# Expert stage of a decoder layer: fetched rows dealt unevenly, the last gate unit stored in parts, final norms interleaved

## What was changed

The fetched rows are dealt by a new function `paced`: three in each of the first eight iterations, about 6.07 in the others, four in each of the four iterations after the last key; the turn from u rows to v rows moves from iteration 64 to 68. The last unit of `g` is stored in three transfers (keys 0 to 15, 16 to 63, 64 to 127) with a semaphore of its own for the first; readers wait for the parts that they need, and the buffers that share its room are arranged anew. VectorE's first uses wait for the tokens' rows alone (`rows_loaded`) and no longer for `yg`. The norms of the fetched tiles come three iterations later, and in the last loop the statistics of a tile, the centering of the tile before and the gain of the one before that take turns, with `mv` in two buffers.

```diff
+FIRST = 16
+LAST_UNIT = [(0, FIRST), (FIRST, 64), (64, KEYS)]
+    def store_unit(self, sp, a, u, gbuf):
+        units = DENSE // UNIT
+        t0 = u * UNIT
+        parts = [(0, KEYS)] if u < units - 1 else LAST_UNIT
+        for k, (i0, i1) in enumerate(parts):
+            done = self.g_first if u == units - 1 and k == 0 else self.g_stored[u % 2]
+            sp.dma_start(a.g[i0:i1, :, t0:t0 + UNIT].rearrange("i p t -> p i t"), gbuf[:, u % 2, i0:i1, :]).then_inc(done, 16)
+    def wait_half(self, eng, q):
+        units = DENSE // UNIT
+        stores = (units + 1 - q) // 2 + (len(LAST_UNIT) - 2 if q == (units - 1) % 2 else 0)
+        eng.wait_ge(self.g_stored[q], 16 * stores)
+        if q == (units - 1) % 2:
+            eng.wait_ge(self.g_first, 16)
...
+        def paced(e):
+            rise, fall = 3 * min(e, ROWS), 4 * max(0, min(e - KEYS, 4))
+            steady = 2 * HALF - 3 * ROWS - 4 * 4
+            return rise + fall + steady * max(0, min(e - ROWS, KEYS - ROWS)) // (KEYS - ROWS)
+        turnover = min(e for e in range(KEYS) if paced(e) >= HALF)
+        def used_before(e):
+            return HALF if e == turnover else paced(e)
+        drained = KEYS + 4
...
-                sp.dma_start(xg[:], a.x1[DENSE:T].rearrange("(b p) d -> p b d", p=P)).then_inc(const_loaded, 16)
-                ahead.room_free(sp)
+                sp.dma_start(xg[:], a.x1[DENSE:T].rearrange("(b p) d -> p b d", p=P)).then_inc(rows_loaded, 16)
+                sp.wait_ge(ahead.g_first, 16)
                 load_g(0)
                 load_g(1)
...
+                ahead.wait_half(sp, 1 - late)
                 load_v(0)
                 load_v(1)
...
                         load_u(e + 2)
+                        if e + 2 == FIRST:
+                            ahead.wait_half(sp, late)
...
-                ahead.room_free(pool)
+                ahead.wait_half(pool, 1 - late)
...
-                dve.wait_ge(const_loaded, 64)
+                dve.wait_ge(rows_loaded, 16)
                 for e in range(KEYS + ROWS):
+                    first, after = used_before(e), used_before(e + 1)
+                    middle = first + (after - first + 1) * 2 // 3
...
+                    for q in range(first, middle):
+                        use(q)
                     if e < KEYS:
-                        for q in range(e * PER, e * PER + 4):
-                            use(q)
...
                         low_u(e + 2)
+                    for q in range(middle, after):
+                        use(q)
                     if e < KEYS:
-                        for q in range(e * PER + 4, e * PER + PER):
-                            use(q)
...
-                    if 0 <= e - KEYS - 1 < GB:
+                    if 0 <= e - drained < GB:
                         dve.wait_ge(gain_loaded, 32)
-                        statistics(e - KEYS - 1)
-                        gain_of(e - KEYS - 1)
+                        statistics(e - drained)
+                        centered(e - drained)
+                        gain_of(e - drained)
                 add_slice(KEYS - 1)
-                for k in range(GB, LAST + 1):
-                    statistics(k)
-                    if k > GB:
-                        gain_of(k - 1)
-                gain_of(LAST)
+                for k in range(GB, LAST + 3):
+                    if k <= LAST:
+                        statistics(k)
+                    if GB <= k - 1 <= LAST:
+                        centered(k - 1)
+                    if GB <= k - 2 <= LAST:
+                        gain_of(k - 2)
```

More of the change, by code:

```diff
@@ L1267, in __init__ @@
         self.x_loaded, self.u_loaded, self.g_stored = s.sem("x_loaded"), s.sems("u_loaded", 2), s.sems("g_stored", 2)
+        self.g_first = s.sem("g_first")
     def load(self, sp, a):
@@ L1273, in load @@
             sp.dma_start(self.ut[:, e], a.uT[e]).then_inc(self.u_loaded[e], 16)
-    def room_free(self, eng):
+    def store_unit(self, sp, a, u, gbuf):
         units = DENSE // UNIT
-        for q in range(2):
-            eng.wait_ge(self.g_stored[q], 16 * ((units + 1 - q) // 2))
+        t0 = u * UNIT
[9 more added lines that the diff above has]
+            eng.wait_ge(self.g_first, 16)
 def spread_stage(nc, a, weights, ahead):
@@ L1361, in _ @@
                         u = at // per_unit
-                        t0 = u * UNIT
                         sp.wait_ge(unit_done, u + 1)
-                        sp.dma_start(a.g[:, :, t0:t0 + UNIT].rearrange("i p t -> p i t"), gbuf[:, u % 2]).then_inc(g_stored[u % 2], 16)
+                        ahead.store_unit(sp, a, u, gbuf)
                     for m, part in gating_after(at):
@@ L1530, in experts_stage @@
         xh, xl, ut, room = ahead.xh, ahead.xl, ahead.ut, ahead.room
-        sizes = (KT * DENSE, RING * D, 2 * ROWS * P)
-        starts = [sum(sizes[:i]) for i in range(3)]
-        yt, fetched, vt = (room[:, at:at + size] for at, size in zip(starts, sizes))
+        late = ((DENSE // UNIT) - 1) % 2
+        spans = ((late * KEYS * UNIT, KT * DENSE), ((1 - late) * KEYS * UNIT, RING * D), ((1 - late) * KEYS * UNIT + RING * D, 2 * ROWS * P))
+        yt, fetched, vt = (room[:, at:at + size] for at, size in spans)
         yt = yt.rearrange("p (k n) -> p k n", k=KT)
@@ L1545, in experts_stage @@
         ident = s.sb("ident", [P, P])
-        stats, mv, rstd = s.sb("stats", [P, 2, 6]), s.sb("mv", [P, 2]), s.sb("rstd", [P, 2])
+        stats, mv, rstd = s.sb("stats", [P, 2, 6]), s.sb("mv", [P, 2, 2]), s.sb("rstd", [P, 2])
         center, power = s.sb("center", [P, 2]), s.sb("power", [P, 1])
         ps = s.psum("ps", [P, 8, 512])
+        rows_loaded = s.sem("rows_loaded")
         x_loaded, const_loaded, place_loaded = ahead.x_loaded, s.sem("const_loaded"), s.sem("place_loaded")
@@ L1620, in _ @@
                         load_v(w + 2)
-                    if e == KEYS // 2:
+                    if e == turnover:
                         sp.wait_ge(dots_done, 1)
@@ L1624, in _ @@
                         sp.dma_start(xg[:, 1], a.ln2_b).then_inc(gain_loaded, 16)
-                    if e == KEYS:
+                    if e == drained:
                         sp.wait_ge(fetched_used, 2 * HALF)
@@ L1666, in _ @@
                         mm.then_inc(y_full, 1)
-                pe.wait_ge(const_loaded, 64)
+                pe.wait_ge(const_loaded, 48)
                 for b in range(TILES):
@@ L1719, in _ @@
                         high_v(w)
-                    if 0 <= e - KEYS - 1 < GB:
-                        standardize(e - KEYS - 1)
+                    if 0 <= e - drained < GB:
+                        standardize(e - drained)
                 for k in range(GB, LAST + 1):
@@ L1745, in _ @@
                     rows, row = row_of(k)
-                    inverse_deviation(pool, rows, mv, power, rstd[:, k % 2:k % 2 + 1], var_ready, rstd_ready, k + 1)
+                    inverse_deviation(pool, rows, mv[:, k % 2], power, rstd[:, k % 2:k % 2 + 1], var_ready, rstd_ready, k + 1)
                     if k > 0:
@@ L1785, in statistics @@
                     rows, row = row_of(k)
-                    if k >= 2:
-                        dve.wait_ge(standard, k - 1)
                     if k >= GB:
@@ L1796, in statistics, with centered @@
                     dve.drain()
-                    layer_norm_stats(dve, [row[:, 0:512], row[:, 512:1024]], rows, stats, mv, var_ready, rstd_ready, k + 1)
-                    dve.scalar_tensor_tensor(center[:rows, k % 2:k % 2 + 1], mv[:rows, 0:1], -1.0,
+                    dve.bn_stats(stats[:rows, 0, :], row[:, 0:512])
+                    dve.bn_stats(stats[:rows, 1, :], row[:, 512:1024])
+                    dve.drain()
+                    dve.bn_aggr(mv[:rows, k % 2], stats[:rows])
+                    dve.drain()
+                    dve.tensor_scalar(mv[:rows, k % 2, 1:2], mv[:rows, k % 2, 1:2], EPS, None, ALU.add).then_inc(var_ready, 1)
+                def centered(k):
+                    rows, row = row_of(k)
+                    dve.wait_ge(rstd_ready, k + 1)
+                    if k >= 2:
+                        dve.wait_ge(standard, k - 1)
+                    dve.scalar_tensor_tensor(center[:rows, k % 2:k % 2 + 1], mv[:rows, k % 2, 0:1], -1.0,
                                              rstd[:rows, k % 2:k % 2 + 1], ALU.mult, ALU.mult)
@@ L1809, in _ @@
                 low_u(1)
-                dve.wait_ge(const_loaded, 64)
+                dve.wait_ge(rows_loaded, 16)
                 for e in range(KEYS + ROWS):
-                    if e == KEYS // 2:
+                    first, after = used_before(e), used_before(e + 1)
+                    middle = first + (after - first + 1) * 2 // 3
+                    if e == turnover:
                         dve.drain().then_inc(dots_done, 1)
                     if 0 <= e - ROWS - 1 < KEYS:
+                        if e == ROWS + 1:
+                            ahead.wait_half(dve, late)
                         add_slice(e - ROWS - 1)
```

(3 more changed lines are left out.)

## The computation

```python
def peer_block(xb):                      # e: chosen experts, g: their softmax weights
    a = jax.nn.gelu(jnp.einsum('thkd,td->thk', u_tab[e], xb))
    return jnp.einsum('thk,thkd->td', (g * a), v_tab[e])

f = peer_ffn(x1, ...)
e = jax.nn.sigmoid(x1 @ wpg) * (p @ wpp)
return layer_norm(ALPHA * x1 + f + e, l2g, l2b)     # y
```

## Where the time went without the edit

| what | value |
|---|---|
| time, median of 3 runs | 3500.32 us (3495.72 to 3500.78) |
| the profiled execution: time, span | 3505.27 us, 3502.9 us |
| TensorE / VectorE / GpSimd busy, share of the span | 88% / 70% / 35% |
| one use of a fetched row on VectorE, u (L1775) and v (L1780) | 1221 ns and 1280 ns, x384 each |
| one gather on GpSimd (L1736), u and v | 1465 ns and 1315 ns, x384 each |
| gate multiply on VectorE (L1826) | 892 ns, x128 |
| TensorE busy from 1603.3 to 1687.0 us | 59.4 of 83.7 us |
| TensorE busy from 1800 to 3440 us | all |

### One profiled run, no edit

How to read it: one execution, slowest core, us unless ns; L and a number is a source line. 1 busy time by engine, 2 the same in 40 slices (tenths; PEclk the granted TensorE clock), 3 DMA queues, 4 the chain that set the end, 5 groups by cost and what they waited for, 6 DMA issues and landing times.

```text
span 3502.9 us, 52963 instructions
## 1 busy us (share of the span) xinstructions
PE 3079.2 (88%) x21424; PEld 2088.9 (60%) x21424; DVE 2453.4 (70%) x4417; ACT 820.5 (23%) x1175; POOL 1226.9 (35%) x867
## 2 busy tenths in 40 slices
PE   5799966489999637875899999999999999999995
PEld 2455565268887525553566666666666666666663
DVE  4111055238888868866888888888888888888875
ACT  3111023211221133431222222222222222222221
POOL 0000000022222000006666666666555555555533
PEclk9899977599999869987999999999999999999997
DMA  7211133556766359999999999899999988999972
GB/s 221 77 58 58 76 114 109 192 170 208 225 204 211 113 166 223 221 215 355 351 316 321 322 320 317 317 319 320 332 320 320 321 317 318 319 319 319 319 274 70
DMA packets 474271, 846.58 MB, mean 242 GB/s; under 512 B 242248, under 2 KB 270192, under 8 KB 470448
## 3 DMA queue, kind: packets, MB, share of 16 engines
q1 hardware_dynamic: 363456, 440.79, 38.3%
q0 software_dynamic: 110592, 402.70, 33.5%
HBM read 751.52 MB, written 93.19 MB: 241 GB/s over the span
## 4 chain that ended last, share of the span: by engine, by line
PE 54%; DVE 3%; DMA 2%; DVEq 2%; POOL 1%; issue 1%; ACT 0%; SPq 0%; POOLq 0%; ACTq 0%
PE experts_ps L1664 26%; PE experts_ps L1651 24%; PE spread_ps L1395 2%; POOL ahead_room L1736 1%; DVE spread_hot_r L1497 1%; DVE spread_hot_h L1500 1%; PE spread_ps L1419 1%; DVEq L1499 1%; DMA ahead_room<-in_u_rows,experts_place 1%; PE spread_ps L1420 1%; DMA scratch_g<-ahead_room 1%; PE spread_ps L1404 1%; DMA experts_yg<-scratch_base 1%; DMA spread_piece<-in_w_merge 0%; DVEq L1508 0%
## 5 line engine op out<-in xcount | busy, mean ns | idle before, releaser
L1651 PE MATMUL experts_ps<-ahead_xh,experts_uh 128*128 128x352 f16 x2048 | 644.5, 315 | 49.1 <-DVE experts_ul L1755 49.1
L1736 POOL DMA_INDIRECT ahead_room<-in_u_rows,experts_place x384 | 562.5, 1465 | 349.4 <-DVE experts_dot L1775 246.9
L1736 POOL DMA_INDIRECT ahead_room<-in_v_rows,experts_place x384 | 504.9, 1315 | 410.5 <-DVE experts_yg L1780 325.6
L1664 PE MATMUL experts_ps<-experts_hh,experts_vh 128*128 128x352 f16 x2048 | 641.0, 313 | 7.1 <-DVE experts_vl L1760 7.1
L1651 PE MATMUL experts_ps<-ahead_xl,experts_uh 128*128 128x352 f16 x2048 | 644.3, 315 | 0.0
L1651 PE MATMUL experts_ps<-ahead_xh,experts_ul 128*128 128x352 f16 x2048 | 644.1, 315 | 0.0
L1664 PE MATMUL experts_ps<-experts_hl,experts_vh 128*128 128x352 f16 x2048 | 640.9, 313 | 0.0
L1664 PE MATMUL experts_ps<-experts_hh,experts_vl 128*128 128x352 f16 x2048 | 640.8, 313 | 0.0
L1775 DVE CUSTOM_DVE_ANT_0 ahead_room<-ahead_room,experts_xg 128x1024 f32<-128x1024 f32 x384 | 450.5, 1221 | 47.1 <-DMA experts_yg<-scratch_base 34.6
L1780 DVE SCALAR_TENSOR_TENSOR experts_yg<-ahead_room,experts_hs,experts_yg 128x1024 f32<-128x1024 f32 x384 | 469.8, 1280 | 0.1
L1708 ACT ACTIVATE experts_act_a<-experts_ps 128x704 f32<-128x704 f32 x128 | 96.8, 756 | 1286.2 <-PE experts_ps L1651 1286.2
(11 more groups left out here) (248 smaller groups left out, 4397.6 us busy)
## 6 DMA issues: line engine op xcount, KB each, us to landing
finish_wq<-in_wq SPq DMA_DIRECT2D x36, 2048.0 KB, 9.7
ahead_ut<-in_uT SPq DMA_DIRECT2D x128, 512.0 KB, 7.8
ahead_room<-in_v_slices SPq DMA_DIRECT2D x128, 512.0 KB, 6.7
scratch_g<-ahead_room SPq DMA_DIRECT2D x11, 4096.0 KB
experts_g<-scratch_g SPq DMA_DIRECT2D x128, 352.0 KB, 5.8
scratch_z<-project_z SPq DMA_DIRECT2D x10, 1984.0 KB, 7.1
project_piece<-in_w_in SPq DMA_DIRECT2D x30, 512.0 KB, 4.9
mix_za<-scratch_z SPq DMA_DIRECT2D x10, 960.0 KB, 5.7
```

The costliest lines, as they stand in the source:

```text
L1651: mm = pe.matmul(ps[:, 2 * (e % 2) + c, 0:CH], w[:, e % 2, k, :], x[:, k, c * CH:(c + 1) * CH], start=k == 0 and j == 0, stop=k == KT - 1 ...
L1664: mm = pe.matmul(ps[:, 4 + 2 * (w % 2) + c, 0:CH], v[:, w % 2, m, :], h[:, turn % 2, m, c * CH:(c + 1) * CH], start=m == 0 and j == 0, sto ...
L1736: pool.indirect_dma_start(fetched[:, slot], None, u_rows if q < HALF else v_rows, bass.IndirectOffsetOnAxis(ap=place[:, b, k:k + 1], axis= ...
```

## Timing with the edit

The kernel now needs 0.8% less time.

The changed kernel takes 3471.86 us (median of 4 runs, 3467.56 to 3473.37), the kernel before 3498.68 us (4 runs): 26.8 us less, a ratio of 0.992 with a 95% interval of 0.9907 to 0.9932. The profiled execution took 3467.56 us, its span is 3465.7 us.

A forecast was written before the change was run, and what follows sets the result against it. From about 1603 us TensorE was taken to set the time, two 7.16 us steps per iteration. The terms 25 + 5 + 1.5 + 4 - 1.5 = 34 us led from 3500 to 3466 us, range 3454 to 3482.

The forecast's parts named there:

- The steps of the start: First eight expert-stage iterations: three rows each cut a step from 11.3 to 7.8 us; seven steps save 25 us.
- 5 of the 7.1 us of waiting for the first slice of v: Start of the expert stage: of TensorE's 7.1 us wait for the split of v, some 5 us go.
- The first stall: Wait for the third u slice: the longest, 26.0 us, stays almost whole; early reads may bring 1.5 us.
- no part of the split store helps: Third u slice's load: storing in parts moves no byte ahead of it, behind the whole store on the same queue.
- The tail: End of the kernel: each of six tiles loses GpSimd's 0.56 us and a handover from VectorE's chain, 4 us saved.
- The loss of 1.5 us from four rows in each of the last iterations and the later norms: After the last key: four rows take VectorE about 6.9 us against 7.16, norms move three iterations later; 1.5 us lost.

## Review

### Why the prediction was right, and where its sum was off

The kernel became 26.8 us faster; 34 us were forecast, to 3466 us, and the measured 3471.86 us lie inside the range. The main cause is the one forecast: in the first eight iterations of the expert stage TensorE has one step of 7.16 us (48 matmuls on a slice of u, a "u step"), while VectorE had six fetched rows, 6 x 1.14 us, and 2.7 us of its own work, and then waited for gathers (10.8 us in all). With three rows VectorE keeps ahead of TensorE. With six rows put back in every iteration and all else left changed, the kernel took 3499.09 us (ratio to the kernel before 0.9995, interval 0.9986 to 1.0004); with the uneven dealing alone it took 3472.27 us (0.9927). With four rows in these iterations it took 3480.45 us, 8.6 us more than with three. A row less takes work from VectorE and a gather from the transfer engines at once; what share each has was not separated.

- **The steps of the start, forecast at 7.8 us each instead of 11.3, and 5 of the 7.1 us of waiting for the first slice of v: right.** The distance from the third u step to the first step on v fell from 83.7 to 54.1 us, 29.6 against the forecast 30. The steps took 7.16 us each but for the first, which took 8.9 us at a granted clock of 0.82; the wait for v fell to 2.2 us. Of the 29.6 us, 22.0 are TensorE's idle time and 7.6 its own busy time, at a granted clock of 0.97 instead of 0.87 over the stretch. Other kernels with the same dealing show 56.4 to 59.5 us for this stretch, so 24 to 30 us is what can be said of the term.
- **The first stall (up to the third u step, which waits for its load), forecast 1.5 us shorter: wrong sign.** The third u step starts 50.2 us after the stage ahead has ended, instead of 47.6. That no part of the split store helps was forecast rightly: with one store instead of three the step is at 50.4 us and the time 3470.3 us. What was missed is that VectorE's early uses free slots of the ring, so two more gathers and the next loads of the gate matrix and of u go out while the transfer engines are full (397 GB/s). With VectorE waiting again for yg (the fetched tokens' output rows, not needed until later) the distance was 48.0 us, with the dealing alone 47.1 us; in five kernels with the early uses it was 50.2 to 53.0 us. In the total it doesn't show clear of the noise: with that wait put back the kernel took 3469.77 us.
- **What could have been had there.** With yg, gate, identity and the first v slices moved out of the way, the third u step came 36.1 us after the stage ahead and the kernel took 3464.07 us; with two rows instead of three in each of the first eight iterations as well, 3457.18 us (ratio 0.9876). The 2.8 MB taken out of the way explain about half of the 14 us at the measured 408 GB/s; the rest stays open.
- **The tail (from TensorE's last step on v to the end), forecast 4 us shorter: right in size (3.4 us), the mechanism only in part.** The forecast took GpSimd's 0.56 us and a handover out of VectorE's chain in each tile. But GpSimd's power operation, 0.52 us, stayed on the chain, now behind its addition of 2.35 us; what left it is VectorE's statistics. A tile fell from 5.18 to 4.48 us, which gives 2.9 us over four tiles, and the first gain comes 0.5 us sooner. With the old loop put back the tail was 45.1 us again and the kernel took 3476.36 us.
- **The loss of 1.5 us from four rows in each of the last iterations and the later norms: absent.** From the first step on v to TensorE's last it is 1770.4 us against 1770.7. Rows, split and addition fit into 7.16 us with 0.35 us to spare, and no gather was late.

In the two profiles these distances add up to 30.7 us of the 34: the first stall is about 4 us short of the forecast (1.5 forecast, 2.7 lost), tail and ramp another 1 us, and the absent loss gives nearly 2 us back, so that the sum is nearer than its terms. The remaining 4 us, to the 26.8 us between the medians, lie between executions: the profiled one of the changed kernel was the fastest of its four (3467.56 us), and its 54.1 us from the third u step to the first step on v are the shortest of five kernels with this dealing. That this stretch makes the difference is likely, but not shown.

### What to carry to other kernels

Read which engine is the slowest in the ramp of a pipeline by itself: here the bounding engine had half of its steady work there, side work dealt evenly was too much, and moving it into the steady part cost nothing (1770.4 against 1770.7 us). Before an early start is counted as a gain, ask whether the resource that ends the wait is full: here, on full transfer engines, earlier issues gained nothing (50.2 against 47.6 us), and taking loads out of the way of the one in question did (36.1 us). Deferring loads and thinning the side work went together here: 3464.07 us with the first, 3457.18 us with both.

### What the hardware showed

- The centering (a multiply of two 128x1 operands) took 2.29 us on VectorE instead of 0.16 where it met an addition on GpSimd: in the kernel before it ran from 3463.76 to 3466.05 us, the addition from 3463.70 to 3466.04 us. The Trainium skill, page "SBUF — State Buffer", section "SBUF: two separate sides", says that the port pair shared by VectorE and GpSimd is an exclusive lock held for a whole instruction, also for a VectorE operation with two SBUF inputs against a GpSimd operation that reads SBUF. The trace agrees: the two end together, and of the nine centerings before, the three that began just behind such an addition took 2.29 to 2.31 us, the others 0.15 to 0.16. Here an operation of one element per partition paid for the other engine's whole tile.
- The stores of the gate units, in pieces of 256 bytes, ran at 218 GB/s with the transfer engines at 0.96; the loads behind them at some 408 GB/s. The Trainium skill, page "DMA: Bandwidth & Descriptors", section "Specifications", gives 512 bytes as the least transfer for the full rate; this agrees in direction. That the pieces' size is the cause was not tried.
- Splitting one 4 MB store into three moved where the queue's sequencer stands still, from 16.43 us at a load behind the stage's barrier to 9.35 us at the stores ahead of it and 7.53 us at that load, and so put 9 us between the stage's last work and the next stage's first step.
